# Sums of squares between the stages of a two-block model: four tiles side by side on a quarter of TensorE's columns each

## The chip, the cores and the metric

The kernel runs on all 8 cores of one Trainium2 chip, as one program. Each core works on its own 128 tokens of the second block and recomputes what it needs of the first. The metric is the time on the device of the slowest core, in microseconds (us), as the median of several runs. A core has TensorE (PE in the profile), whose weight loads the profile shows as PEld, VectorE (DVE), ScalarE (ACT), GpSimd (POOL) and SyncE (SP), which issues most DMAs.

## What is computed

Two transformer-like blocks, one behind the other, on 1024 tokens of width 1024, float32. What matters here is how the first block ends:

```python
mix = _token_mixer(_rms_norm(h, pre_mix_g[l]), ...)          # ends in a product with w_out
h = h + _rms_norm(mix, post_mix_g[l])
ffn = _channel_mixer(_rms_norm(h, pre_ffn_g[l]), ...)        # w_up, conv, gelu * up, w_down
h = h + _rms_norm(ffn, post_ffn_g[l])
# second block:
u = rms_norm(h, g_mix[i]); z = u @ w_in[i]

def _rms_norm(z, g):
    zf = z.astype(jnp.float32)
    zf = zf * lax.rsqrt(jnp.mean(zf * zf, axis=-1, keepdims=True) + RMS_EPS)
    return (zf * g.astype(jnp.float32)).astype(z.dtype)
```

So four norms over the 1024 features stand between stages: that of `mix`, that of `h` ahead of the feed-forward stage, that of `ffn`, and that of `h` ahead of the second block.

## The kernel before

Activations lie with features on partitions: an array is 8 tiles (m = 0 to 7) of 128 features by 1024 tokens, and work between the stages goes by halves of 512 tokens (b = 0, 1; `HALVES`). The mean of squares over the features is a sum over partitions and tiles: ScalarE squares a tile's half (128x512), and TensorE multiplies it by a 128x128 matrix of ones, adding up over the 8 tiles in PSUM, so that every partition holds the sum. Large products are made of three products of rounded parts (`w_hi`, `w_lo` with `u_hi`, `u_lo`), each one pass; the products with ones are plain float32, and each of them is two instructions in the trace.

The four norms times two halves are 8 sums, numbered (q, b) with q = 0 to 3. In code: `half_square(q, b, m)` on ScalarE (L2188 to L2194) squares into one of four half tiles (`half_tile`, the halves of `sq` and `sums`); `half_sum(q, b, m)` on TensorE (L935 to L940) is the product with ones. Each square counts `half_sq`, each product counts `half_added`; a square waits until the product four places before it has read its buffer. `half_root` (L2196) makes exp(-0.5 ln(sum / 1024 + eps)) into `rs`, each function behind a load of its table.

The order on each engine is the order in the code, each engine's queue being in order. There are two seams, built alike: the first from the output product of the mixer to the feed-forward stage (q = 0 and 1), the second from the feed-forward stage's last down product to the second block's input product (q = 2 and 3).

- TensorE, q even: in the loop over b and m of the output product (L953) the products of sum (0, 0) stand behind the tiles m = 0 to 3 of b = 1, two behind each; those of (2, 0) stand behind each tile m of b = 1 of the down product (L1021). The 8 products of (q, 1) follow in a row.
- TensorE, q odd: `first_units` (L979 on) runs the first two weight units of the next stage (j = 0, 1) for b = 0, then for b = 1, one k at a time (3 instructions each, L993), where k waits for DVE's low part of `u` (`lo`, L1293). In j = 0 the product of sum (q, b) with tile k stands behind each k.
- VectorE, `half_residuals` (L1574): adds of the stage's last products (L1558, L1664), then for each tile `residual` (scale by `rs`, L1582; add into h, L1587) and `low` (L1293). `residual(0, 0)` and `residual(0, 1)` stand among the last adds of b = 1 and the rest behind them, and `residual(1, 0)` waits for the second `half_root`.
- ScalarE, `half_norms` (L2205): 8 squares of (q, 0), 8 of (q, 1) with the first root among them, then for each m `high(0, m)` (L2209, the high part of u) and the square (q+1, 0, m), with the second root behind m = 2; then the same for b = 1; then the third root (of 1024 columns), whose result scales the first outputs of the next stage.
- GpSimd splits each weight unit into `w_hi` and `w_lo` (L563, L572) when TensorE has used up the one two places before it; SyncE loads the units.

The lines of the products of the recurrence (L716, L749, L772) come into the argument as well: they are 64x64 (or 64x32) products, whose operands lie on one half of the partitions and whose result goes to one half, so that four of them fill the array; one alone can't.

Of the kernel before, what the change touches and what calls it, by code (L numbers as in the profile page):

```python
# [28 lines left out]
ACT = mybir.ActivationFunctionType  # L29
AX = mybir.AxisListType  # L30

P = 128
T = 1024
HT = T // 2
D = 1024
KT = D // P
# [129 lines left out]
def build_program(nc, x_in, p_in, weights, params, consts, dists, w2_in, a2_in, g2_in, eye_in, own_w, gain_in, out):  # L166
    ctx = ExitStack()
    with ctx:
# [10 lines left out]
        def sem(name):  # L179
            return ctx.enter_context(nc.semaphore(name))  # L180
# [168 lines left out]

        half_sq, half_added, half_var, half_rs = sem("half_squared"), sem("half_added"), sem("half_var"), sem("half_rs")  # L350
        half_tile = [t[:, c] for t in (sq, sums) for c in (slice(0, HT), slice(HT, T))]
        setup_done = sem("setup_done")

        def steps(name, names, streams=1, offset=0):
# [235 lines left out]
        def _(pe):  # L590
# [341 lines left out]
            for i in range(NP):  # L932
                head_variance(1, i)

            def half_sum(q, b, m):  # L935

                pe.wait_ge(half_sq, KT * (2 * q + b) + m + 1)
                if m == 0:
                    pe.wait_ge(*(a_gl.at(2 * NP - 1, "ln"), (half_var, b + 1), d_f.at(NF1 - 1, "evu"), d_f_last.at(KT * b + KT - 1, "add"))[q])
                mm(ps[1 if q == 2 else 3][:, HALVES[b]], ptile("ones"), half_tile[m % 4], start=m == 0, stop=m == KT - 1).then_inc(half_added, 1)  # L940

            for b in range(2):

                for m in range(KT):
                    n = U_OUT1 + KT + b * KT // 2 + m // 2
                    pe.wait_ge(w_ready, n + 1)
                    if m > 1:
                        pe.wait_ge(*d_o1.at(KT * b + m - 2, "add"))
                    for k in range(NP):
                        if m == 0:  # L950
                            pe.wait_ge(*d_gl.at(NP * b + k, "lo"))
                        for j, (w, x) in enumerate(((w_hi, m1_hi), (w_hi, m1_lo), (w_lo, m1_hi))):
                            ins = mm(ps[m % 2][:, HALVES[b]], w[n % 2][:, NP * (m % 2) + k, :], x[:, k, HALVES[b]],  # L953
                                     start=k + j == 0, stop=k == NP - 1 and j == 2)
                    ins.then_inc(*((w_used, 1) if m % 2 else p_o1.inc("m")))
                    if b and m < NP:
                        for k in (2 * m, 2 * m + 1):
                            half_sum(0, 0, k)
            for m in range(KT):
                half_sum(0, 1, m)  # L960

# [17 lines left out]
            def first_units(n0, q, xh, xl, st_lo):  # L979

                for b in range(2):
                    for j in range(2):
                        n = n0 + j
                        pe.wait_ge(w_ready, n + 1)
                        if j:
                            pe.wait_ge(half_var, b + 1 + (q - 1) // 2 * 3)
                        elif b == 0 and q == 1:
                            pe.wait_ge(*d_o1.at(2 * KT - 1, "add"))
                        for k in range(KT):
                            if j == 0:  # L990
                                pe.wait_ge(*st_lo.at(KT * b + k, "lo"))
                            for i, (w, x) in enumerate(((w_hi, xh), (w_hi, xl), (w_lo, xh))):
                                ins = mm(ps[j][:, HALVES[b]], w[n % 2][:, k, :], x[:, k, HALVES[b]], start=k + i == 0, stop=k == KT - 1 and i == 2)  # L993
                            if b and k == KT - 1:
                                ins.then_inc(w_used, 1)
                            if j == 0:
                                half_sum(q, b, k)

            first_units(U_FFN1, 1, u2_hi, u2_lo, d_h1l)
            n0 = U_FFN1 + 2  # L1000
# [13 lines left out]
            for b in range(2):  # L1014
                for m in range(KT):
# [6 lines left out]
                    ins.then_inc(w_used if b and m == KT - 1 else dn_last, 1)  # L1022
                    if b:
                        half_sum(2, 0, m)
            for m in range(KT):
                half_sum(2, 1, m)

# [872 lines left out]
        def _(act):  # L1900
# [284 lines left out]
            act.wait_ge(*d_gl.at(2 * NP - 1, "lo"))  # L2185
            for m in range(KT):
                act.dma_start(h[:, m, :], x_in[m]).then_inc(x_ld[m], 16)
            def half_square(q, b, m):  # L2188
                i = KT * (2 * q + b) + m
                if i > 3:  # L2190
                    act.wait_ge(half_added, i - 3)
                if q % 2 == 0:
                    act.wait_ge(*(d_f_last if q else d_o1).at(KT * b + m, "add"))
                A(half_tile[i % 4], (h if q % 2 else o1)[:, m, HALVES[b]], ACT.Square).then_inc(half_sq, 1)  # L2194

            def half_root(k, bank, c, st):  # L2196

                act.wait_ge(half_added, 4 * KT * (k // 3) + KT * (1, 2, 4)[k % 3])
                if k % 3 == 2:
                    act.wait_ge(*st.at(2 * KT - 1, "scale"))  # L2200
                A(rs[:, c], bank[:, c], ACT.Ln, bias=pcol("rms_eps"), scale=1.0 / D).then_inc(half_var, 1)
                act.wait_ge(half_var, k + 1)
                A(rs[:, c], rs[:, c], ACT.Exp, scale=-0.5).then_inc(half_rs, 1)
# [367 lines left out]
```

## Time and profile before

| | us |
|---|---|
| median of 3 runs | 1827.34 (1826.88 to 1829.67) |
| the profiled execution, its own time | 1830.93 |
| its span on the slowest core (core 2) | 1829.1 |
| spans of the 8 cores | 1811.1 to 1829.1 |
| TensorE busy, of the span | 1718.0 (94%) |
| VectorE busy | 1199.0 (66%) |
| ScalarE busy | 463.2 (25%) |
| GpSimd busy | 624.8 (34%) |

A busy share is an average over stages. Each seam has its own limits, and these are read from the chain of work that ended last and from the timeline, in microseconds from the span's start. The first seam lies at 615 to 699 us, the second at 1412 to 1486 us.

### The profile page before, as it was taken

Reading aid. Unit: us, or ns where it says so; the run is one execution under the profiler, and the core shown is the slowest. Engines: PE = TensorE matmul, PEld = TensorE weight load, DVE = VectorE, ACT = ScalarE, POOL = GpSimd, SP = SyncE. Lnnn points to the kernel's source line nnn. Section 1 sums busy time; section 2 is a strip of 40 time slices with the busy share of each in tenths; the row PEclk is TensorE's granted clock in tenths of the full one; section 3 lists DMA queues with packets and bytes.
Section 4 is the critical chain, followed back from the end, with each engine's and each line's share of the span. In section 5 each row is a group of like instructions: output and inputs, shape, how many; then the busy total and the mean of one; then the engine's idle time right before and its main releaser. Section 6 shows DMA issues by size and latency. Waiting matters only on the chain.

```text
span 1829.1 us, 24679 instructions; the slowest of 8 cores (1811.1 to 1829.1 us)
## 1 busy us (share of the span) xinstructions
PE 1718.0 (94%) x10670; PEld 1309.3 (72%) x10670; DVE 1199.0 (66%) x1180; ACT 463.2 (25%) x629; POOL 624.8 (34%) x246
## 2 busy tenths in 40 slices
PE   5999999859987899999999999999997899999998
PEld 4777777757765657887877878878775478665784
DVE  5466689823344587878878878788787653233783
ACT  4444310023354252000000000000001650043773
POOL 2543444323323524444444444444443145000000
PEclk9999999979999999999999999999998999999887
DMA  5123253281235411111111111111111012483991
GB/s 165 46 87 98 87 156 82 78 223 66 95 95 173 168 35 47 47 46 47 47 46 47 49 55 46 47 46 47 46 47 46 12 38 78 157 303 128 338 322 53
DMA packets 77595, 175.62 MB, mean 96 GB/s; under 512 B 26408, under 2 KB 32936, under 8 KB 77488
## 3 DMA queue, kind: packets, MB, share of 16 engines
q1 hardware_dynamic: 43312, 137.44, 23.3%
q10 hardware_dynamic: 34176, 36.61, 6.5%
q8 instruction: 84, 1.38, 0.3%
q14 instruction: 23, 0.19, 0.0%
HBM read 154.07 MB, written 19.92 MB: 95 GB/s over the span
## 4 chain that ended last, share of the span: by engine, by line
PE 80%; DVE 10%; ACT 3%; DMA 2%; issue 2%; ACTq 1%; POOL 1%; SPq 0%; DVEq 0%; POOLq 0%
PE ps L601 47%; PE ps L1208 5%; PE ps L1037 4%; PE ps L1070 3%; PE ps L810 3%; PE ps L716 2%; DVE blk_x L1461 2%; PE ps L1084 2%; DVE blk_t L1458 2%; PE ps L953 2%; PE ps L940 2%; PE ps L993 2%; PE ps L623 1%; PE ps L749 1%; PE ps L1123 1%
## 5 line engine op out<-in xcount | busy, mean ns | idle before, releaser
L563 POOL TENSOR_TENSOR w_hi<-w_raw,cst 128x1024 fp32r<-128x1024 f32 x120 | 301.2, 2510 | 881.6 <-PE ps L601 569.0
L601 PE MATMUL ps<-u_hi,w_hi 128*128 128x512 f32 x1072 | 338.4, 397 | 28.9 <-DVE u_lo L1293 21.3
L601 PE MATMUL ps<-u_lo,w_hi 128*128 128x512 f32 x1072 | 332.3, 391 | 0.0
L601 PE MATMUL ps<-u_hi,w_lo 128*128 128x512 f32 x1072 | 331.9, 391 | 0.0
L572 POOL TENSOR_TENSOR w_lo<-w_raw,w_hi 128x1024 fp32r<-128x1024 f32 x120 | 314.5, 2621 | 9.4
L601 PEld LDWEIGHTS ps<-u_hi,w_hi 128*128 128x128 f32 x1072 | 201.5, 189 | 79.2 <-issue 22.4
L601 PEld LDWEIGHTS ps<-u_hi,w_lo 128*128 128x128 f32 x1072 | 202.5, 189 | 42.7
L601 PEld LDWEIGHTS ps<-u_lo,w_hi 128*128 128x128 f32 x1072 | 202.4, 189 | 42.6
L1647 DVE TENSOR_TENSOR o<-o,ps 128x1024 f32<-128x1024 f32 x160 | 195.4, 1221 | 37.8 <-PE ps L601 30.7
L2238 ACT ACTIVATE f_hi<-sq 128x1024 fp32r<-128x1024 f32 x22 | 23.3, 1061 | 476.1 <-DVE sq L1652 476.1
L601 PE MATMUL ps<-f_hi,w_hi 128*128 128x512 f32 x336 | 111.6, 413 | 0.0
L601 PE MATMUL ps<-f_lo,w_hi 128*128 128x512 f32 x336 | 104.5, 392 | 0.0
L601 PE MATMUL ps<-f_hi,w_lo 128*128 128x512 f32 x336 | 104.3, 392 | 0.0
L1628 DVE SCALAR_TENSOR_TENSOR sq<-fpu,par,sq 128x1024 f32<-128x1024 f32 x44 | 98.8, 2246 | 1.6
L1628 DVE SCALAR_TENSOR_TENSOR cg<-fpg,par,cg 128x1024 f32<-128x1024 f32 x44 | 98.8, 2245 | 1.6
L1292 DVE TENSOR_TENSOR own_lo<-ring,own_hi 128x1024 fp32r<-128x1024 f32 x64 | 75.7, 1221 | 21.9 <-ACT own_hi L2335 21.3
L601 PEld LDWEIGHTS ps<-f_hi,w_hi 128*128 128x128 f32 x336 | 54.3, 188 | 35.8 <-DVE o L1647 26.9
L601 PEld LDWEIGHTS ps<-f_lo,w_hi 128*128 128x128 f32 x336 | 63.1, 188 | 14.4
L601 PEld LDWEIGHTS ps<-f_hi,w_lo 128*128 128x128 f32 x336 | 63.1, 188 | 14.3
L2236 ACT ACTIVATE cg<-cg 128x1024 f32<-128x1024 f32 x22 | 23.3, 1061 | 191.2 <-DVE cg L1628 191.2
L2335 ACT ACTIVATE own_hi<-ring 128x1024 fp32r<-128x1024 f32 x64 | 65.8, 1055 | 19.9 <-PE ps L1208 19.9
L1638 DVE TENSOR_TENSOR fpu<-ps,rs 128x1024 f32<-128x1024 f32 x22 | 27.0, 1225 | 60.2 <-PE ps L601 60.2
(353 smaller groups left out, 2810.1 us busy)
## 6 DMA issues: line engine op xcount, KB each, us to landing
w_raw<-weights SPq DMA_DIRECT2D x120, 512.0 KB, 3.5
ring<-own_weights SPq DMA_DIRECT2D x114, 512.0 KB, 8.9
x<-xT SPq DMA_DIRECT2D x8, 512.0 KB, 12.7
o_scr<-o_st ACTq DMA_DIRECT2D x16, 256.0 KB, 2.4
o<-o_scr ACTq DMA_DIRECT2D x2, 2048.0 KB, 20.0
h<-xT ACTq DMA_DIRECT2D x8, 512.0 KB, 9.6
bon_scr<-q ACTq DMA_DIRECT2D x4, 512.0 KB, 2.6
kap_scr<-k_st ACTq DMA_DIRECT2D x4, 512.0 KB, 3.4
```

Of the source, the lines that this page charges most:

```text
L563: return nc.gpsimd.tensor_tensor(dst, src, ones, ALU.mult)
L572: nc.gpsimd.tensor_tensor(w_lo[s][:], w_raw[s][:], w_hi[s][:].bitcast(F32), ALU.subtract).then_inc(w_ready, 1)
L601: ins = mm(acc[:, c], w[s][:, k, :], x[:, c], start=start and j == 0, stop=stop and j == 2)
L716: ins = mm(dst[half_of(hh ^ across), j, :], a(r, j), b(r, j), start=t == 0, stop=t == len(terms) - 1)
L810: ins = mm(ps[1][:, HT:], w[n % 2][:, NP * (j % 2) + k, :], x[b][:, k, :], start=k + q == 0, stop=k == NP - 1 and q == 2)
L1037: ins = mm(ps[j % 2][:, c], w[n % 2][:, k, :], x[:, k, c], start=k == 0 and q == 0, stop=k == KT - 1 and q == 2)
L1070: ins = mm(acc[:, c], lhs, ring[n % RING][:, c], start=start, stop=stop)
L1208: ins = mm(acc[:, c], x[:, k, :], w[:, c], start=first and k + j == 0, stop=last and k == KT - 1 and j == 2)
L1292: return V.tensor_tensor(dst, src, hi.bitcast(F32), ALU.subtract)
L1628: V.scalar_tensor_tensor(out=dst[:], in0=src[:, q:T + q], scalar=par[:, bass.ds(tile_ + fc + 2 * NF1 * q, 1)], in1=dst[:], op0=ALU.mult, o ...
L1647: V.tensor_tensor(o1[:, m, :], o1[:, m, :], ps[2 + m % 2][:], ALU.add).then_inc(*d_fa.inc(f"add{m}"))
L2335: A(own_hi[n % HB][:], ring[n % RING][:], ACT.Copy).then_inc(*a_wh.inc("hi"))
```

## The change

A sum (q, b) is no longer 8 products with 128 columns of ones. Its tiles are taken four at a time. Tile k of four (k = 0 to 3) is multiplied by 32 columns of ones, and the result goes to the 32 partitions of PSUM from 32k on; two such groups (behind m = 3 and m = 7) add up. The bank then holds four partial sums, each on 32 partitions alike. ScalarE copies the bank to SBUF (`quarters`, scaled by 1/32), and one product with 128 columns of ones (`half_total`) adds the four and spreads the sum over all partitions. The values stay the same but for rounding.

Where each goes: the group of m = 3 or 7 stands where the product of that m stood. `half_total(0, 0)` stands behind tile m = 4 of b = 1 of the output product; `half_total(2, 0)` right behind the down product; `half_total(q, 1)` of q = 0, 2 behind k = 1 of j = 0, b = 0 in `first_units`; and `half_total(q, b)` of q = 1, 3 behind k = 1 of j = 1. The copy stands in ScalarE's queue right behind the square of m = 7 and waits for both groups. `quarters` takes the place of `cg`, which the feed-forward stage alone uses. Semaphores now count 9 a sum.

```diff
+        GROUP = KT + 1
+        quarters = at("quarters", [P, HT], A4 + 24.0625)
+            def sum_bank(q, b):
+                return ps[1 if q == 2 else 3][:, HALVES[b]]
+
             def half_sum(q, b, m):
 
-                pe.wait_ge(half_sq, KT * (2 * q + b) + m + 1)
-                if m == 0:
+                if m % 4 < 3:
+                    return
+                i = 2 * q + b
+                if m == 3:
                     pe.wait_ge(*(a_gl.at(2 * NP - 1, "ln"), (half_var, b + 1), d_f.at(NF1 - 1, "evu"), d_f_last.at(KT * b + KT - 1, "add"))[q])
-                mm(ps[1 if q == 2 else 3][:, HALVES[b]], ptile("ones"), half_tile[m % 4], start=m == 0, stop=m == KT - 1).then_inc(half_added, 1)
+                for k in range(4):
+                    pe.wait_ge(half_sq, GROUP * i + m - 3 + k + 1)
+                    mm(sum_bank(q, b)[32 * k:32 * k + 32], ptile("ones")[:, 0:32], half_tile[k], start=m == 3, stop=m == KT - 1).then_inc(half_added, 1)
+
+            def half_total(q, b):
+
+                pe.wait_ge(half_sq, GROUP * (2 * q + b) + GROUP)
+                mm(sum_bank(q, b), ptile("ones"), quarters[:], start=True, stop=True).then_inc(half_added, 1)
...
+                    if b and m == NP:
+                        half_total(0, 0)
...
+                            if j == 0 and b == 0 and k == 1:
+                                half_total(q - 1, 1)
+                            if j and k == 1:
+                                half_total(q, b)
...
+            half_total(2, 0)
             for m in range(KT):
                 half_sum(2, 1, m)
...
             def half_square(q, b, m):
                 i = KT * (2 * q + b) + m
-                if i > 3:
-                    act.wait_ge(half_added, i - 3)
+                if m > 3:
+                    act.wait_ge(half_added, GROUP * (2 * q + b) + m - 3)
                 if q % 2 == 0:
                     act.wait_ge(*(d_f_last if q else d_o1).at(KT * b + m, "add"))
                 A(half_tile[i % 4], (h if q % 2 else o1)[:, m, HALVES[b]], ACT.Square).then_inc(half_sq, 1)
+                if m == KT - 1:
+                    act.wait_ge(half_added, GROUP * (2 * q + b) + KT)
+                    A(quarters[:], sum_bank(q, b), ACT.Copy, scale=1 / 32).then_inc(half_sq, 1)
 
             def half_root(k, bank, c, st):
 
-                act.wait_ge(half_added, 4 * KT * (k // 3) + KT * (1, 2, 4)[k % 3])
+                act.wait_ge(half_added, GROUP * (4 * (k // 3) + (1, 2, 4)[k % 3]))
```

## Rows read from the trace of the kernel before

**Rows 1.** The page: its first line, and TensorE's busy time.

```profile
span 1829.1 us, 24679 instructions; the slowest of 8 cores (1811.1 to 1829.1 us)
PE 1718.0 (94%) x10670; PEld 1309.3 (72%) x10670; DVE 1199.0 (66%) x1180; ACT 463.2 (25%) x629; POOL 624.8 (34%) x246
```

**Rows 2.** Chain that ended last, first seam (start us, us, what).

```profile
623.03 1.72 PE ps L940 x4
624.75 2.77 PE ps L953 x12
...
643.81 0.06 DVE o L1558
...
656.48 0.63 ACT sums L2194
...
663.87 0.75 DVE u_lo L1293
...
691.48 0.87 PE ps L940 x2
...
695.91 0.04 DVE rs L1610
...
698.92 21.16 PE ps L601 x92
```

**Rows 3.** Timeline of TensorE, recurrence (start, us, engine, line, operation, tiles, shape).

```profile
431.22 1.88 PE L828 MATMUL ps<-sg,g 128*128 128x512 f32 x4
433.02 0.27 PE L716 MATMUL ps<-turns 64*64 64x64 f32 x2
433.04 0.27 PE L716 MATMUL ps<-kap_r,s_m 64*64 64x64 f32 x2
433.13 0.23 PE L716 MATMUL ps<-turns 64*64 64x64 f32 x2
...
433.19 0.23 PE L716 MATMUL ps<-u_m,turns 64*64 64x64 f32 x2
...
435.49 0.50 PE L810 MATMUL ps<-ya_hi,w_hi 128*128 128x512 f32 x1
435.82 0.40 PE L810 MATMUL ps<-ya_lo,w_hi 128*128 128x512 f32 x1
```

**Rows 4.** Timeline of ScalarE, first seam.

```profile
639.33 0.69 ACT L2201 ACTIVATE rs<-ps,par 128x512 f32<-128x512 f32 x1
...
657.02 1.13 ACT L2194 ACTIVATE sq<-h 128x512 f32<-128x512 f32 x2
...
659.30 1.28 ACT L2201 ACT_TABLE_LOAD   x1
...
673.36 0.72 ACT L2209 ACTIVATE u_hi<-h,par 128x512 fp32r<-128x512 f32 x1 [1.76 <-DVE h L1587]
```

**Rows 5.** Timeline of VectorE, the last low parts of b = 1 of the first seam.

```profile
687.44 1.63 DVE L1293 SCALAR_TENSOR_TENSOR u_lo<-h,par,u_hi 128x512 fp32r<-128x512 f32 x2
```

**Rows 6.** Chain that ended last, second seam.

```profile
1421.37 0.86 PE ps L940 x2
...
1437.95 0.64 ACT rs L2203
...
1478.23 0.86 PE ps L940 x2
...
1485.44 10.92 PE ps L1037 x48
```

**Rows 7.** Stretches: TensorE busy (instructions), granted clock, DMA share, GB/s.

```profile
655.00:660.00 5.00, 2.98 (x7) 0.80 0.30 105
1437.00:1444.00 7.00, 2.66 (x5) 1.00 0.24 75
```

**Rows 8.** Stretches: busy of PE, PEld, DVE, ACT, POOL; clock, DMA.

```profile
656.40:671.00 14.60, 12.89 (x32) 6.50 (x32) 12.18 (x18) 12.09 (x19) 0.00 (x0) 0.88 0.06 24
671.00:689.00 18.00, 17.96 (x65) 12.16 (x65) 16.93 (x25) 10.75 (x19) 0.00 (x0) 1.00 0.00 1
```

More of the change, by code:

```diff
@@ L2187, in _, with sum_bank @@
                 act.dma_start(h[:, m, :], x_in[m]).then_inc(x_ld[m], 16)
+            def sum_bank(q, b):
+                return ps[1 if q == 2 else 3][:, HALVES[b]]
             def half_square(q, b, m):
                 i = KT * (2 * q + b) + m
-                if i > 3:
-                    act.wait_ge(half_added, i - 3)
+                if m > 3:
+                    act.wait_ge(half_added, GROUP * (2 * q + b) + m - 3)
                 if q % 2 == 0:
```

## The prediction

> **What bounds the kernel now.** I read the page first. TensorE is busy for 94% of the slowest core's span [rows 1], which says that TensorE's time counts in most places, but not in which. So I then read the chain of waits through the two seams, where all 64 products with ones lie [rows 2, 6], and the timelines of ScalarE and VectorE beside it [rows 4, 5]. Three kinds of stretch come out, and the reader should see them before any price is put on the change:
>
> - Stretch A: the tiles of b = 1 of the output product, from 623 to 643.7 us. TensorE never waits: its own tiles and the products with ones follow each other on the chain [rows 2]. The second seam has the same from 1421 us on, up to the root whose exponential ends at 1438.6 [rows 6].
> - Stretch B: from VectorE's last add of b = 1 to the last low part of b = 0. Here the chain goes through ScalarE: last square, then squares of the next norm, a high part, the second root with two table loads, a high part, and VectorE's `low(0, 3)` at 663.87 [rows 2]. TensorE has time to spare.
> - Stretch C: b = 1 of `first_units` and the third root. TensorE is on the chain with one product of 0.86 behind each k, to 692.35 (691.48 + 0.87), and then the root, VectorE's scaling at 695.91 and the feed-forward stage at 698.92 [rows 2]. VectorE's last low part ended at 689.07, 3.3 before TensorE's last sum [rows 5].
>
> **The price of one group.** A product with ones is 0.86 (1.72 for two, [rows 2]): two instructions of 0.43. No product here has 128 rows and 32 columns, so I bound it. The nearest rows are the 64x64 products [rows 3]. At 433.02 two products `turns` and at 433.04 two products `kap_r` start; the same four start their second instruction from 433.13 on, and the next four start at 433.19, 0.06 later. 64 columns in two passes at full clock last 0.053 us (1.72 / 4 / 512 x 64), so four instructions run in the time of one, although a product's second instruction stands ahead of the next product in the code. By this row a group is two rounds of 0.43 = 0.86 instead of 3.44. The change between the shapes costs something. From 128x128 to tiles: the last L828 instruction ends at 431.22 + 4 x 0.43 = 432.94, the first small one starts at 433.02, and its follower comes 0.11 later instead of 0.06: about 0.14. Back: the first L810 is followed after 0.33 instead of 0.23 (2.77 / 12, [rows 2]), and I give its start the 0.08 of the way in and a little: about 0.2. So a group is 0.86 + 0.34 = **1.2 us**. Its bounds are 0.86 (switches hidden) and 3.44 + 0.34 = 3.8 (each product in turn). I take 1.2, as the row with four tiles is nearest; what it doesn't show is four streams from the same 128 partitions, as there only two streams share each half.
>
> The Trainium skill ("TensorEngine Tiling (Array Packing)", Key Properties) says that a change of tiling mode drains TensorE; the row's 0.34 is such a price. The Trainium skill ("TensorE: Matmul & The Clock Gate", Measured speedup vs the span model) gives 3.07 times for four narrow products rather than 4. By it a group would be 3.44 / 3.07 + 0.34 = 1.46, and the sum below 8 x 0.26 = 2.1 higher.
>
> The copy reads 128x512 of PSUM; the logarithm on the same shape took 0.69 [rows 4]. I take 0.65, and it is 0.5 to 0.8 in any case. From TensorE's end to ScalarE's start I add 0.2.
>
> **First seam, A.** Removed: 8 x 0.86 = 6.9. Added: 2 groups, 2.4, and `half_total(0, 0)`, 0.86. The copy hides behind tile m = 4 (2.77 for a tile, [rows 2]). The root: the total ends near 637.1, logarithm 0.69, table 1.28, exponential 0.63 end at 639.9; VectorE wants it behind the add of m = 5, at 640.6. It is in time by 0.7. **-3.6**. GpSimd's splits of a unit take 5.1 (two of 624.8 / 246, [rows 1]) against 5.5 and more for TensorE's two tiles of it, so they stay hidden, barely where no sum stands between; that pair of tiles had none before either. No queue of DMAs is touched.
>
> **First seam, B.** Let T be the end of VectorE's last add (656.40 before; the last square starts at 656.48, [rows 2]). Before, `low(0, 3)` came at 663.87, T + 7.47 [rows 2]. Now: square to T + 0.7; the group's last product alone, as the other three have run, 0.86, and 0.2: T + 1.8; copy: T + 2.45; two squares 1.13 [rows 4]: 3.55; high part 0.7 and square 0.6: 4.85; table 1.28: 6.15; logarithm, table, exponential: 8.75; high part: 9.45. TensorE's total is done by T + 4.2 (0.86 behind six instructions), so it is not what is late; the copy's wait is. Queued behind that wait on ScalarE are squares (1, 0, 0) and (1, 0, 1), `high(0, 2)` and the root, and VectorE waits for the last two. **+2.0**. Behind it VectorE was busy for 16.93 of 18 us [rows 8], so there is little to make it good with.
>
> **First seam, C.** The copy of (1, 0) waits for the group behind k = 7, and `high(1, 0)` stands behind it: TensorE's k = 7 ends at 672.7, group 673.7, copy 674.5, so the high part moves from 673.36 [rows 4] to 674.45 and `low(1, 0)` by 0.5. From there VectorE sets the pace, since TensorE loses 0.86 behind each k and needs 0.7 a k against VectorE's 2.1 (16.93 us for 25 operations, three for each of 8 tiles, [rows 8]). Last low part: 689.07 + 0.5. Then k = 7, 0.7; group, 1.2; two k of j = 1, 1.4 (the copy hides there); total, 0.86: 4.2 against the 3.3 of before. The third root starts 0.5 + 0.9 = **+1.4** later, and the rest of the chain follows it; TensorE's own end of j = 1 is earlier.
>
> First seam: -3.6 + 2.0 + 1.4 = **-0.2**.
>
> **Second seam.** A: two groups between 1421.2 and 1428.9. Behind the first, four squares must follow before the second can end. Then copy, 1429.8; total, which here has nothing in between, 1430.75; group (2, 1), whose first product lets the fifth square go at 1432.05; table, logarithm, table, exponential: 1436.6 against 1438.59 [rows 6]: **-2.0** where 8 products went. B as above: **+2.0**. C: VectorE's last low part moves by 0.55 to 1475.8; k = 7, group: 1477.75; 24 instructions and the total, 6.3, and the turn of h, 0.9: TensorE goes on at 1485.0, against 1485.44 [rows 6]. The root gives the same 1485.0, so both bind. **-0.45**.
>
> **Sum.** -0.2 - 0.45 = -0.65. The profiled execution took 1830.93 for a span of 1829.1, 3.6 above the median of the runs, and I take the difference onto the median: 1827.34 - 0.65 = **1826.7 us**. Of 64 products of 0.86 (55 us of TensorE), some 33 go; nearly none of it reaches the end. A measurement of this kernel tells about 0.2% (3.65 us) from no change.
>
> **Rivals.**
>
> 1. *The four don't run side by side.* For: four streams from all 128 partitions are shown by no row, and each product has a wait and a count of its own. Against: [rows 3]. Some 8 groups lie on the chain; two at a time (2.06 each) give +6.9, 1833.6, and one after another (3.8) +20.6, 1847.3. Chance 0.16.
> 2. *TensorE's clock drops in the thinned stretches.* In B and C TensorE now works 0.7 of each 2.1 us. For: in 655 to 660 us, after a pause of 2 us behind products waiting for squares, the granted clock averaged 0.80, so part of it was at 1.2 GHz [rows 7]. Against: in the second seam 2.66 busy of 7 us stayed at full 2.4 GHz [rows 7]. If it falls where C ends, k = 7, group, two k and total double: +3.5 a seam, up to +7: 1830 to 1834. Chance 0.17. The Trainium skill ("TensorE: Matmul & The Clock Gate", What's actually happening) has the default state throttled and activity release it; by it the thin stretches are at risk.
> 3. *Faster: the copy's wait in B is hidden after all*, if VectorE, stopped at `low(0, 3)`, makes up the 2.0 in each seam by its later tiles. For: VectorE's operations next to GpSimd's splits are long and could shorten when they move apart. Against: from 656.4 to 689 GpSimd does nothing, and VectorE has hardly a gap behind `low(0, 3)` [rows 8]. -0.65 - 4.0: 1822.7. Chance 0.13.
>
> **How the numbers follow.** The forecast has 0.54, with its own range 1823.5 to 1831: groups of 0.86 give -2.7 more, the smaller prices of switches, copy and latencies twice over give +4. Within 0.2% is 0.47 (0.42 of the forecast, 0.05 of rival 2). Faster is 0.19 (rival 3 and 0.06 of the forecast), slower 0.34 (rival 1, 0.12 of rival 2, 0.06 of the forecast). The range reaches from rival 3 to rival 1 at two at a time and a clock loss with it: 1822.5 to 1837.
>
> **What the changed kernel's profile would show.** The product rows as 128 of shape 128x32, with four starting within some 0.03 us and the next four 0.43 later; 16 rows of the totals, 8 copies near 0.65. The output product's add of m = 5 3.6 earlier after the seam's start; from the last add to `low(0, 3)` 9.45 instead of 7.47; from the last low part to the third root 4.2 instead of 3.3. Wrong it would be if groups take over 1.5, if the granted clock in C falls under 0.9, or if `low(0, 3)` isn't what comes late.

## The result, and the profile after

The kernel became slower. The median of five runs is 1839.26 us against 1827.43 us for the kernel before, run beside it; the ratio of the runs is 1.005, with a 95% interval of 1.0037 to 1.0064, which is 7 to 12 us. The prediction had 1826.7 us and a range of 1822.5 to 1837.0. One execution of each kernel was far above the others (1890.86 and 2012.72 us), with the cores of one die slower at a lower clock; such executions are in none of the ratios and intervals of this document.

The page of the changed kernel (its first line and two rows of busy time):

```profile
span 1835.8 us, 24707 instructions; the slowest of 8 cores (1812.3 to 1835.8 us)
...
PE 1695.9 (92%) x10686; PEld 1282.9 (70%) x10686; DVE 1202.9 (66%) x1180; ACT 465.5 (25%) x637; POOL 627.4 (34%) x246
```

TensorE is busy for 22 us less than in [rows 1], with 16 instructions more, and ScalarE has the eight copies. The kernel is slower all the same. So the first question is whether the groups do what they should. The timeline of TensorE on core 2 (start, us, engine, line, tiles, shape) says yes:

```profile
688.13 0.62 PE L950 MATMUL ps<-sq,cst 128*32 128x512 f32 x2
688.14 0.62 PE L950 MATMUL ps<-sums,cst 128*32 128x512 f32 x2
688.58 0.60 PE L950 MATMUL ps<-sq,cst 128*32 128x512 f32 x2
688.60 0.60 PE L950 MATMUL ps<-sums,cst 128*32 128x512 f32 x2
```

Each row is two products that start together; the next pair starts 0.01 later, and the second instructions of all four start 0.45 later. Four products side by side take two rounds of some 0.45 us, the pattern of [rows 3].

The chain of waits of core 2, first seam (start us, us, what), begins well:

```profile
629.86 1.00 PE ps L950 x8
630.86 5.67 PE ps L968 x24
...
640.48 0.86 PE ps L955 x2
```

L968 is what L953 was. Where two products with ones stood on the chain with 1.72 [rows 2], a group of four (eight instructions) stands with 1.00, and the total with 0.86. Further on the same chain turns:

```profile
656.88 0.64 ACT sums L2219
...
657.57 1.56 PE ps L950 x2
...
659.14 0.60 ACT quarters L2222
659.74 1.04 ACT sq L2219 x2
...
666.50 0.76 DVE u_lo L1315
...
667.30 0.96 PE ps L1010 x3
668.27 1.90 PE ps L950 x8
670.16 0.61 ACT sq L2219
670.78 0.62 ACT u_hi L2237
...
671.42 0.75 DVE u_lo L1315
...
674.35 2.52 PE ps L1010 x6
676.88 1.92 PE ps L950 x8
...
678.82 0.60 ACT quarters L2222
679.42 0.62 ACT u_hi L2237
```

Three things are to be seen. First, at 657.57 the group's last product and then the copy (`quarters`) stand between the last square and the squares of the next norm: that was forecast. Second, at 668.27 a whole group stands on the chain **between a low part and a high part**: VectorE's low part lets TensorE do k = 3, then the group runs, then ScalarE's fifth square (the first that waits for the group), and only then the high part behind that square in ScalarE's order, for which VectorE waits. At 676.88 the copy does the same to `high(1, 0)`. In the kernel before, the chain from `low(0, 3)` to the last low parts of b = 0 was VectorE's own work, and TensorE's tiles and products with ones in turn from there on; ScalarE was on neither part:

```profile
663.87 0.75 DVE u_lo L1293
...
670.32 0.68 DVE u_lo L1293
...
671.04 0.98 PE ps L993 x3
672.02 0.86 PE ps L940 x2
```

Third, these groups of the changed kernel take 1.90 and 1.92 where the other ones take 1.00. The table by stretch of core 2 shows why (us, busy of PE, PEld, DVE, ACT, POOL, the granted clock, the DMA share):

```profile
665.00:671.00 6.00, 3.70 (x13) 1.52 (x14) 4.12 (x6) 3.44 (x7) 0.00 (x0) 0.77 0.00 0
671.00:681.00 10.00, 8.32 (x28) 3.67 (x27) 7.18 (x11) 5.47 (x10) 0.00 (x0) 0.80 0.00 0
681.00:700.00 19.00, 16.52 (x73) 10.24 (x72) 12.67 (x19) 11.00 (x17) 4.33 (x2) 1.00 0.00 1
...
706.00:710.00 4.00, 4.00 (x13) 3.12 (x12) 3.93 (x3) 0.00 (x0) 2.67 (x1) 0.60 0.09 20
```

Granted clocks of 0.77 and 0.80 in a mean mean that part of the stretch was at 1.2 GHz and the rest at 2.4. VectorE, busy for 16.93 of 18 us of 671 to 689 in [rows 8], is busy for 7.18 of 10. And at 706 to 710, in the first microseconds of the feed-forward stage, TensorE is busy all the time at a mean of 0.60; in the kernel before, the stage's first 10 us were at 1.00 (core 2):

```profile
699.00:709.00 10.00, 10.00 (x44) 8.28 (x45) 9.82 (x7) 1.06 (x1) 4.06 (x2) 1.00 0.26 85
```

**Where the time went.** Stage by stage, as the mean of the eight cores' records of one profiled execution each, in us ("last add" is VectorE's last add of b = 1; low(b, 7) the last low part of half b; root 2 the end of the exponential of b = 1; FF the feed-forward stage, from VectorE's first scaling by the third root, 1.3 ahead of TensorE's first product, to the first product of the last down unit, where the second seam starts):

```
                         before  after   diff
first seam
  b = 1 to add of m = 5   24.59  20.68  -3.91
  last add to root 2       6.84   9.32  +2.48
  root 2 to low(0,7)       8.64   9.73  +1.09
  low(0,7) to low(1,7)    17.19  18.60  +1.41
  low(1,7) to FF          8.58   9.83  +1.25
FF                      715.07 716.74  +1.67
second seam
  start to root           26.33  24.65  -1.68
  last add to low(0,7)    15.27  19.02  +3.75
  low(0,7) to low(1,7)    16.63  18.49  +1.86
  low(1,7) to next stage   9.93   9.48  -0.45
sum                                     +7.47
```

The stretches left out (from the add of m = 5 to the last add, and from the second seam's first root to its last add) are equal to 0.01. The 7.5 us lie in the ratio's 7 to 12; what is left is within the scatter of the stages ahead of the first seam, where the cores enter at 568 to 592 us after and 570 to 581 before.

**The same stretches, core by core.** The eight cores of one execution run the same instructions, but their clocks fall at different moments. So the changed kernel's cores can be sorted: those whose clock was full for the whole of a stretch (to within 0.3 us), and the others, which had 1.2 GHz in part of it:

```
                          before   after, full clock    after, other cores
first seam
  low(0,7) to low(1,7)     17.19   17.76 (3, 7)         18.32 to 19.25
  low(1,7) to FF            8.58    9.32 (1,2,3,5,6)    10.69
second seam
  last add to root          6.84    8.57 (6)             9.43 to 9.87
  root to low(0,7)          8.43    8.43 (1)             9.34 to 9.94
  low(0,7) to low(1,7)     16.63   17.34 (1, 6)         17.91 to 19.29
  low(1,7) to next stage    9.93    9.29 (all but 4)    10.83
```

In the first seam no core had full clock from the last add to low(0,7), and all eight had 3.4 us at 1.2 GHz at the start of FF. In the kernel before, too, part of the time between the last add and the root was at 1.2 GHz (in four cores in the first seam, in five in the second), and every core took 6.84 all the same. Cores 1 and 3 of the changed kernel in the second seam, from the root to low(0,7):

```profile
1460.90:1469.30 8.40, 4.72 (x20) 2.10 (x20) 7.57 (x12) 5.84 (x10) 0.00 (x0) 1.00 0.00 0
```

```profile
1448.00:1457.90 9.90, 7.58 (x19) 3.45 (x20) 7.66 (x12) 5.83 (x10) 0.00 (x0) 0.51 0.00 0
```

Core 1 has the same waits in the same order as core 3, but its chain is VectorE's own from 1461.50 to 1468.42, with no group on it, as `high(0, 5)` ends 0.1 ahead of the low part that needs it; core 3's goes through a group of 1.90 at 1451.05 and the fifth square. So **the wait of the fifth square costs nothing at full clock** and some 1.5 us at 1.2 GHz.

Put together at full clock, the changed kernel would be at -3.9 + 1.7 + 0 + 0.6 + 0.7 in the first seam (the 1.7 and the 0 are the second seam's 8.57 and 8.43, and the copy-free run below has the 0 in the first as well) and at -1.7 + 1.7 + 0 + 0.7 - 0.6 in the second: an estimate of **-0.8 us** in all. The measured +7.5 has 8.2 us more, 1.7 of them in FF.

### The profile page after: what moved, and what is told of

It reads as the page before. It is cut to its first block, busy times and chain, and to the rows that moved or that the text cites. A ratio compares the mean times of both kernels' runs of the same rounds, so it can differ in the third digit from the quotient of the medians.

```text
span 1835.8 us, 24707 instructions; the slowest of 8 cores (1812.3 to 1835.8 us)
## 1 busy us (share of the span) xinstructions
PE 1695.9 (92%) x10686; PEld 1282.9 (70%) x10686; DVE 1202.9 (66%) x1180; ACT 465.5 (25%) x637; POOL 627.4 (34%) x246
## 4 chain that ended last, share of the span: by engine, by line
PE 77%; DVE 12%; ACT 4%; DMA 3%; issue 3%; ACTq 1%; POOL 1%; SPq 0%; DVEq 0%; POOLq 0%
PE ps L604 47%; PE ps L1059 4%; PE ps L1230 3%; PE ps L1092 3%; PE ps L813 2%; PE ps L719 2%; DVE blk_t L1480 2%; DVE blk_x L1483 2%; PE ps L1106 2%; PE ps L968 2%; PE ps L626 1%; PE ps L950 1%; PE ps L1010 1%; DMA ya_scr<-y_st 1%; PE ps L752 1%
```

## The experiments

I had two theories for the 13 us behind the last adds and in the feed-forward stage. **Waits**: the copies, and the high parts queued on ScalarE behind squares and copies that wait for a group. **Clock**: the thinned stretches leave TensorE at 1.2 GHz. As the table by core shows, they aren't rivals: a wait has a price at each clock. The expectations below still set them against each other. All stage times below are means of eight cores as in the first table, unless a core is named. Where a kernel has a ratio, it is against the kernel before, run beside it.

### One sum of each seam grouped

```diff
-        GROUP = KT + 1
+        GROUPED = [(0, 0), (2, 0)]
...
             def half_sum(q, b, m):
...
+                if not grouped:
+                    pe.wait_ge(half_sq, counted(i) + m + 1)
+                    mm(sum_bank(q, b), ptile("ones"), half_tile[m % 4], start=m == 0, stop=m == KT - 1).then_inc(half_added, 1)
+                    return
```

The six other sums are eight products of 128 columns again, with the squares' waits of the kernel before.

> Only the sums over b = 0 of the output tiles of each layer norm seam, (0,0) and (2,0), are taken four side by side with copy and total; the other six stay eight products of 128 columns. Both theories give stretch A its gain, -3.9 us from the first tile of b = 1 to the add of m = 5 in the first seam and about -1.7 to the second seam's root. Theory 'waits' (the copies and the groups' waits behind the last add cost the changed kernel its time) and theory 'clock' (TensorE's thinned stretches behind the last add ran at 1.2 GHz) both expect everything behind the last add as in the kernel before: from the last add to the second root 6.9, low(0,7) to low(1,7) 17.2, feed-forward 715.1. Total about -5: 1822, a ratio of 0.997. If instead the time stays near 1827, stretch A's gain is given back and neither theory is enough; if the feed-forward is 716.7 here too, its 1.6 isn't from the thinned sums.

Measured: 1821.15 us, ratio **0.9969**, interval 0.9959 to 0.998. The first stretch took 20.71 and the second seam's start 24.56. All the others are those of the kernel before, to 0.01 in both seams and 0.13 in the feed-forward stage (714.94). The stages sum to -5.8, and 0.31% of 1827 is 5.7. So this part of the change pays in full, and everything the change loses lies in the other six sums. This is the version that beats both kernels. Its chain (core 2) shows the second half of the first seam as it was: products with ones alternate with tiles, at 0.86.

### Idle products beside the thinned work

```diff
                             if j == 0:
                                 half_sum(q, b, k)
+                                for _ in range(2):
+                                    mm(ps[2][:, HALVES[b]], xh[:, k, 0:P], xh[:, k, HALVES[b]], start=True, stop=True)
...
             first_units(U_FFN1, 1, u2_hi, u2_lo, d_h1l)
+            for _ in range(8):
+                mm(ps[2][:, 0:HT], u2_hi[:, 0, 0:P], u2_hi[:, 0, 0:HT], start=True, stop=True)
```

> The changed kernel, with two idle one-pass products of 128x512 (0.43 us) behind each k of j = 0 of both first_units calls, and eight more behind the last tile of the first seam's first_units, all into a bank that nobody reads; the waits are all those of the changed kernel. Theory 'clock': the stretches at 1.2 GHz behind the last add go; low(1,7) to the third root falls from 8.5 to about 7.2, low(0,7) to low(1,7) from 18.6 towards 17.2, the feed-forward from 716.7 to 715.1, and the second seam likewise; the total falls by 4 to 6 us to about 1834; the last add to the second root stays near 9. Theory 'waits': nothing of it changes, 1838 to 1839, or more for the added work.

Measured: ratio 1.0047 (1.0029 to 1.0065), as the changed kernel; the fall to 1834 that the clock theory expected did not come. The feed-forward went back to 714.92, as the clock theory had it. But low(0,7) to low(1,7) went **up**, to 19.44, in every core and with the granted clock full in all of it:

```profile
664.70:684.10 19.40, 18.41 (x83) 12.38 (x82) 16.36 (x25) 10.23 (x17) 0.00 (x0) 1.00 0.00 1
```

That doesn't count against the clock's part in the changed kernel, whose two cores at full clock took 17.76 there. It is the price of the remedy: each pair of idle products takes 0.45 behind a k, and the group, and what waits for it, comes later by them. They cost 1.7 us against full clock, 0.84 against the mean of 18.60. From root 2 to low(0,7), where the clock was at 1.2 GHz for 3.4 us in every core in spite of them, the run took 9.87. The gain and the loss cancel.

### No copy, no total

In short (the run has these behind a flag, and counts 8 a sum):

```diff
             def half_total(q, b):
...
-                mm(sum_bank(q, b), ptile("ones"), quarters[:], start=True, stop=True).then_inc(half_added, 1)
...
             def half_square(q, b, m):
...
-                    A(quarters[:], sum_bank(q, b), ACT.Copy, scale=1 / 32).then_inc(half_sq, 1)
```

> The changed kernel without the copies and the totals: the roots read each partition's own quarter of the sum (this leaves out the adding of the four parts, so the norms are too small; its time alone is read). Theory 'waits': the last add to the second root goes from 9 to 7.3 or less, and both seams lose 2 to 3 us. Theory 'clock': that goes too, as the copy was priced alone, but the 1.2 GHz stretches behind the last add stay and with them low(0,7) to low(1,7) near 18.6 and the feed-forward at 716.7.

Measured: 1819.08 us in one execution, and a stage sum 6.4 below the kernel before. The last add to root 2 took 6.84, exactly as before: the 2.5 us there are the waits for the copy and the total. Root 2 to low(0,7) took 9.45 in the mean, but the cores fall into two kinds, and they tell how clock and wait work together. In cores 6 and 7 it took 8.6, as before, and in the others 9.0 to 10.0. The chain of core 4, with a mean granted clock of 0.72 from 656 to 662:

```profile
657.03 1.65 PE ps L1022 x3
658.68 1.88 PE ps L960 x8
660.55 0.61 ACT sq L2234
661.17 0.62 ACT u_hi L2252
```

And that of core 6, where the clock was back at full when this group came:

```profile
659.36 0.75 DVE u_lo L1327
660.11 0.67 DVE o L1616
...
661.57 0.66 DVE u_lo L1327
```

In core 4 the three instructions of k = 3 take 1.65 and the group 1.88, and VectorE waits for them. In core 6 the group isn't on the chain at all: at 2.4 GHz it ends just in time. The forecast had counted it as in time, and at full clock it is. Low(0,7) to low(1,7) took 17.19, as before, in the five cores with full clock there, and 17.6 to 19.1 in the others.

The feed-forward took 715.6 for the 716.7 that was expected, and in no core did the clock fall at its start. The 0.6 that it lost against the kernel before came in one wait of TensorE for VectorE, 25 us into the stage.

### Groups in time, but full width

```diff
-mm(sum_bank(q, b)[32 * k:32 * k + 32], ptile("ones")[:, 0:32], half_tile[k], start=m == 3, stop=m == KT - 1)
+mm(sum_bank(q, b), ptile("ones"), half_tile[k], start=m + k == 3, stop=m + k == KT + 2)
```

and without copy and total, which it doesn't need.

> Sums in groups of four with the waits of the changed kernel (the fourth product's square lets the group go), but each product 128 columns wide into one sum, with no copy and no total: TensorE's work is that of the kernel before, its order that of the changed kernel. Theory 'clock': as TensorE's work is not thinned, few stretches at 1.2 GHz are added, the feed-forward is 715.1 and low(1,7) to the third root at most 3.4 - 0.86 = 2.5 over before. Theory 'waits' (here of a group for its fourth square, and square 4 for the group): the second root to low(0,7) is up by at least 0.7 as in the changed kernel, low(0,7) to low(1,7) by 1.4.

Measured: 1833.34 us in one execution. The last add to root 2 took 6.85, root 2 to low(0,7) 9.83, low(0,7) to low(1,7) 18.86, and the second seam's 18.57. TensorE does all the work of the kernel before, with nothing taken away over a seam, and these stretches are as long as in the changed kernel. Four products come together **between** a square and its successor, so that ScalarE waits. The chain of core 2 has the same pattern with a group of 5.49 (eight instructions, at 1.2 GHz in part) on it:

```profile
665.74 5.49 PE ps L960 x8
```

This isn't the changed kernel's sum again, as a group here is 3.43 at full clock and not 1.00. Low(0,7) to low(1,7) was at full clock in every core of both seams, so there the wide groups cost 1.4 to 2.1 by themselves. From the second seam's root to low(0,7), three cores had full clock and took 8.43, as before, and five had not and took 9.80. The fifth square waits for the first product of the group alone, 0.86 here at full clock, and so is in time as in the changed kernel. The clock fell behind the second root of the first seam in all eight cores, where it never did in the kernel before. So it isn't only less work that lets it fall; the same work in bunches does it too.

The feed-forward was 715.88, between the two, but not for the clock, which stayed full at its start in every core (TensorE's pause ahead of it was 0.7 us). As in the kernel without copies, it is one later wait for VectorE:

```profile
727.64 0.73 PE L609 MATMUL ps<-f_hi,w_hi 128*128 128x512 f32 x2 [0.75 <-DVE o L1679]
```

### The squares one place later

```diff
                 for m in range(KT):
                     if m > 1:
                         high(0, m)
-                    half_square(q + 1, 0, m)
+                    if m > 0:
+                        half_square(q + 1, 0, m - 1)
                     if m == 2:
                         half_root(k + 1, bank, HALVES[1], st)
                 for m in range(KT):
                     high(1, m)
-                    half_square(q + 1, 1, m)
+                    half_square(q + 1, m > 0, (m - 1) % KT)
+                half_square(q + 1, 1, KT - 1)
```

> The changed kernel with ScalarE's squares of the odd sums one place later: square (q,b,m-1) follows the high part of tile m, so the wait for a group, and the copy's, stand behind the next high part instead of ahead of it. Nothing else moves. Theory 'waits' (a high part queued behind a square or copy that waits for TensorE's group): from the second root to low(0,7) 9.7 goes to at most 9.0, low(0,7) to low(1,7) from 18.6 to at most 17.5, the last add to the second root from 9.3 to 8.8 (one square fewer ahead of it); the second seam likewise; the total falls by some 5 us against the changed kernel, to 1833. Theory 'clock' (the thin stretches themselves at 1.2 GHz): those two stretches stay at 9.7 and 18.6 wherever the 1.2 GHz stretches lie in them. Both expect the feed-forward to stay at 716.7.

Measured: 1827.83 us, ratio **1.0** (0.9988 to 1.0012), better than the 1833 that was expected; its stages sum to +0.6 against the kernel before, 6.8 less than in the changed kernel. Moving the squares one place gives back all that the change had lost. Root 2 to low(0,7) is 8.64 again, low(0,7) to low(1,7) 17.35, in the second seam 17.23, and the last add to root 2 is 8.71 (8.8 expected). Behind the root the clock did fall: core 0 was at 1.2 GHz for 6.8 us from 651.9 on, right behind its root 2 at 651.6, and took the same 8.6, as did the others, each with 3.4 or 6.8 us at 1.2 GHz. So a stretch at 1.2 GHz costs nothing there as long as nobody waits for TensorE, and the waits theory is right for this stretch. From low(0,7) to low(1,7) the clock was full in every core of both seams. Against the changed kernel's cores at full clock the moved squares are worth 0.4 there (17.76 to 17.35); the other 0.8 of the mean's 1.25 is clock that didn't fall. The chain of core 3 is VectorE's own again where the changed kernel had its groups:

```profile
663.04 0.75 DVE u_lo L1327
663.79 0.67 DVE o L1616
...
665.25 0.66 DVE u_lo L1327
```

The run also holds a comparison within one execution. Five of its cores fell to 1.2 GHz for 3.4 us at the start of the feed-forward stage or just ahead of it, and took 716.5 to 717.0 for it; the other three (1, 3 and 6) didn't and took 715.0 or 715.1. The pause of TensorE ahead of it was 2.01 in all eight. Core 0 and core 3 at its start (688.2 and 699.0):

```profile
688.00:702.00 14.00, 13.82 (x54) 11.26 (x55) 12.62 (x10) 2.12 (x2) 4.65 (x3) 0.88 0.12 39
```

```profile
699.00:713.00 14.00, 14.00 (x62) 11.59 (x63) 12.66 (x9) 2.13 (x2) 6.27 (x3) 1.00 0.14 39
```

### Idle products only ahead of the feed-forward

```diff
             first_units(U_FFN1, 1, u2_hi, u2_lo, d_h1l)
+            for _ in range(8):
+                mm(ps[2][:, 0:HT], u2_hi[:, 0, 0:P], u2_hi[:, 0, 0:HT], start=True, stop=True)
```

> The changed kernel with eight idle one-pass products of 128x512 behind the last tile of the first seam's first_units, while the third root runs, and nothing behind the single k. Theory 'clock' for the feed-forward's 1.6 us: it goes back to 715.0, and nothing else of the changed kernel's seams moves (low(0,7) to low(1,7) 18.6, the last add to the second root 9.3). If the feed-forward stays at 716.7, the idle products of the run before this one gave it back by those behind each k.

Measured: 1832.8 us, ratio 1.0024 (1.0008 to 1.0041). The feed-forward took 715.15 (715.0 to 715.4 in every core), the last add to root 2 took 9.31, root 2 to low(0,7) 9.82. Low(0,7) to low(1,7) is 18.23, which differs by core from 17.8 to 19.7, as the clock happens to lie. In core 1 the granted clock was 1.00 from 700 to 710, over the start of the feed-forward stage. In the second seam core 0 had full clock behind the root and took 8.43 and 17.33, as the changed kernel's cores at full clock did.

Eight products into a bank nobody reads are worth 1.6 us, as they fill the pause in which TensorE waits for the third root (2.01 us in the changed kernel, 0.19 here). The ratio is lower than the changed kernel's by more than that; the rest lies in stretches that the idle products don't touch and in which the clock was low for less of the time than there.

### Only the sums behind the last add, and only the sums over h

The kernel of the first experiment with other lists. With (0,1) and (2,1), `half_total` also moves from behind k = 1 to behind k = 0 in `first_units`:

```diff
-        GROUPED = [(0, 0), (2, 0)]
+        GROUPED = [(0, 1), (2, 1)]
...
+                            if j == 0 and b == 0 and k == 0:
+                                half_total(q - 1, 1)
                             if j == 0:
                                 half_sum(q, b, k)
-                            if j == 0 and b == 0 and k == 1:
-                                half_total(q - 1, 1)
```

> Only the sums (0,1) and (2,1), which end behind the last add, are grouped with copy and total; the other six stay as in the kernel before. Both theories: stretch A keeps the time of the kernel before (24.6; 26.3), the last add to the second root is 8.7 to 9.3 instead of 6.9, and the price is the copy's and the group's wait. Behind the second root theory 'waits' has everything as before (8.6; 17.2; 6.8; feed-forward 715.1), as squares and products with ones alternate again; total about +4: 1831.

```diff
-        GROUPED = [(0, 0), (2, 0)]
+        GROUPED = [(1, 0), (1, 1), (3, 0), (3, 1)]
```

> Only the sums over h, (1,b) and (3,b), are grouped with copy and total; those over the output tiles stay as in the kernel before. Both theories: stretch A 24.6, the last add to the second root 6.9. All that the changed kernel lost behind the second root should be here: to low(0,7) 9.7, low(0,7) to low(1,7) 18.6, to the third root 8 to 9.4, and the feed-forward 716.7. If those stretches are back to the kernel before, the late start in stretch B was their cause. Total about +6: 1833.

Measured, one execution each: 1831.45 and 1832.15 us. With (0,1) and (2,1) alone the last add to root 2 took 9.03 (8.6 or 8.7 in four cores, 9.4 in four) and the second seam's last add to low(0,7) 17.75 (+2.5); everything behind is as before, and the feed-forward 715.13. With the sums over h alone the last add to root 2 took 6.84, root 2 to low(0,7) 9.99, low(0,7) to low(1,7) 19.26, and the feed-forward 716.50. The chain of its core 1 shows the group of the changed kernel in the same place, and at the end two dearer terms, a group and a total where one product was:

```profile
665.97 1.90 PE ps L960 x8
667.87 0.61 ACT sq L2234
668.48 0.62 ACT u_hi L2252
...
692.97 1.64 PE ps L960 x8
...
696.22 0.87 PE ps L967 x2
```

The account closes. Against the kernel before, the three kernels' stage sums are -5.8, +5.05 and +8.1, together +7.35, and the changed kernel has +7.46. The change is three changes, a good one and two bad ones. That it closes to 0.1 is in part luck: with the sums over h alone the first seam's low(0,7) to low(1,7) is 0.7 longer than in the changed kernel and the second seam's 0.7 shorter, as the clock lay, and the start of the second seam, which neither list touches, is 26.7 in both kernels for 26.3 before.

## Why the prediction was wrong, step by step

- **The group, 1.2 us.** Right in mechanism. It stands on the chain with 1.00 at full clock, and the two tiles behind it take 5.67 for 2 x 2.77, so with its switches it is 1.1. Rival 1 (0.16) is out. At 1.2 GHz it takes 1.90, over the 1.5 that the prediction had named as a sign of being wrong. The 3.07 times that the prediction took from the Trainium skill ("TensorE: Matmul & The Clock Gate", Measured speedup vs the span model) is that page's figure for four products of 32 rows each; here the columns are narrow, and the trace has 3.44 / 1.00 = 3.4 times.
- **The copy, 0.65.** 0.60.
- **First seam, A: -3.6.** -3.9, and second seam -1.7 for the -2.0 forecast. The first experiment has the two alone: -5.65 together for -5.6.
- **First seam, B: +2.0.** The step "what is late is the copy's wait, not the total" held in core 2. There `low(0, 3)` came at 666.50, 9.70 behind the last add at 656.80, for 9.45 forecast. Part of the difference is the group's last product at 1.56 instead of 0.86. Without the copy and the total the 2.5 us to root 2 were gone.
- **The clock behind the last add, put at nothing. This is the step that failed.** The forecast's sum prices every wait of B and C and the feed-forward stage with TensorE at full clock. At full clock it is right: -0.65 forecast, -0.8 by the cores that had it. The measured +7.5 is 8.2 more, and it lies in the cores and stretches that had 1.2 GHz. Rival 2 (0.17) had the mechanism, but it priced the fall only "where C ends". There three cores of eight had it (10.69 for 9.32); the rest of the loss fell earlier, on the groups that others waited for, and later, at the start of the next stage.
- **First seam, C: +1.4, and the wait that it left out.** From the last add to the feed-forward stage the changed kernel took +6.2, not 2.0 + 1.4 = +3.4. The prediction said "from there VectorE sets the pace, since TensorE loses 0.86 behind each k". It saw the copy's wait ahead of `high(1, 0)` and priced it at 0.5; at full clock it is 0.6, at 1.2 GHz 1.1 to 2.1. It did not ask what stands behind the **fifth square**, which waits for the group behind k = 3: `high(0, 5)`. At full clock that wait is worth nothing, at 1.2 GHz it is the 1.09 behind root 2. It takes both: with the squares one place later the same stretch at 1.2 GHz cost nothing.
- **First seam, C, its end.** From the last low part to the third root's start 4.2 was forecast. In core 2 of the changed kernel low(1,7) ended at 694.4 and the root started at 698.92: 4.5, with the seam's clock at full. This term was right within 0.3.
- **Feed-forward, 0.** It cost +1.67, nearly all of it in its first 12 us, where all eight cores had 3.4 us at 1.2 GHz. TensorE's pause ahead of the stage had grown from 1.12 to 2.01 us in every core (timeline of TensorE; the bracket is the idle time), since the third root came later and TensorE's tiles of j = 1 ended no later. The kernel before and the changed kernel, core 2:

```profile
698.92 0.72 PE L601 MATMUL ps<-u_hi,w_hi 128*128 128x512 f32 x2 [1.12 <-DVE fpg L1634]
```

```profile
705.02 0.73 PE L604 MATMUL ps<-u_hi,w_hi 128*128 128x512 f32 x2 [2.01 <-DVE fpg L1656]
```

  The thinner work ahead of the pause doesn't let the clock fall without it: with the pause filled (0.2 us) no core fell, and none in the kernel without copies, whose pause was 0.5 to 0.8. With 2.01 us fell eight cores of the changed kernel, five with the squares moved and seven with the sums over h alone. A long pause behind full work was not run. The Trainium skill ("TensorE: Matmul & The Clock Gate", What's actually happening) has activity release the clock; the idle products that gave the 1.6 back agree with it.
- **Second seam, B: "as above", +2.0, and C, -0.45 in all.** The two took +5.2 together, where +1.55 would have closed the prediction's -0.45. The cores at full clock had 1.7 + 0 + 0.7 - 0.6 = +1.8; the other 3.4 is clock. In core 2 it was at 1.2 GHz from 1446.5 to 1456.7 in B and again from 1460.1 on, and the total stands behind the group's last product and six instructions on the chain:

```profile
1451.02 1.92 PE ps L950 x2
1452.93 2.86 PE ps L1010 x6
1455.79 1.38 PE ps L955 x2
```

  The prediction had put the total's end at the last add + 4.2 and called it not late. Here it ended at 1457.17, the last add (1450.2) + 7.0, and it is what the root waits for. The remark "2.66 busy of 7 us stayed at full 2.4 GHz" [rows 7], from the slowest core, was no warrant: in five other cores of the kernel before the clock was at 1.2 GHz for 6.8 us in the same place, without cost, as nothing waited for TensorE there.
- **TensorE's work, "some 33" us less.** By the prediction's own prices it is 55 less 16 groups of 1.2 and 8 totals of 0.86, which is 29. The busy time fell by 22. As nearly none of it reaches the end, this changes nothing in the sum.
- **The range and the chances.** Slower had 0.34 and same 0.47. The rivals each took one price; the result was a wait, made twice as long by the clock, in many places, and this was in none. That the full-clock part came out within 0.2 is in part luck: A was 0.3 better in one seam and 0.3 worse in the other.

What stays open: what exactly lets the clock fall behind the last add, less work or the same work in bunches. Both kinds of kernel had it. In the first seam no core of the changed kernel had full clock up to low(0,7), so the 1.7 and the 0 there are taken from the second. The moved squares together with the first experiment's list, or with the idle products, were not run, nor was a copy on an engine other than ScalarE.

## What to carry to other kernels

When small products are gathered into a group, its producers now wait for the group as a whole: go through the queue of the producing engine and list what stands behind each wait, not only behind the last one. Price each wait at both levels of TensorE's clock: here the slack covered a group of 1.0 us and not one of 1.9, and that was most of the loss. Where the profile has several cores, sort them by their granted clock before trusting a mean. Gather where the chain runs through TensorE alone (here 5.7 us gained with two of eight sums) and leave the others alternating. Work taken off TensorE in a stretch that it does not bound gains nothing, and may be paid for by products at 1.2 GHz wherever somebody waits for them.

## What was not expected of the hardware

- Four fp32 products of 128 rows and 32 columns, all reading all 128 partitions, run side by side: eight instructions in 1.00 us at full clock (forecast: 1.2), as against 3.44 for the four products of 128 columns in turn.
- The same group takes 1.90 us at the lower clock, which is the ratio of the two clocks but for the switches.
- A pause of 1.12 us ahead of the feed-forward stage left TensorE at full clock in all 24 cores of the three runs that had it (before; 715.07 us for the stage); one of 2.01 behind thinner work was followed by 3.4 us at 1.2 GHz in 20 of 24 (716.74 in the mean of the changed kernel). Eight idle products in that pause kept it at full clock (715.15).
- Two idle one-pass products, 0.45 us together, behind each k: low(0,7) to low(1,7) had full clock in every core, and was longer all the same, by 0.84 us against the changed kernel's mean and 1.7 against its cores at full clock.
